# The lower part of a weight chunk is written over its raw chunk, and the raw ring has eight slots instead of four

## The chip, the cores and the metric

The kernel runs on all 8 cores of one Trainium2 chip. Each core takes 128 of the 1024 rows of the sequence and streams the whole set of weights from memory; the cores exchange nothing. The metric is the device time in microseconds of the slowest core.

## The reference

One layer of a hybrid block, D = 1024, all in float32 (biases, gains and the final norm left out here):

```python
u = rmsnorm(x)                                   # (1024, 1024)
b_a, c_a, x_a, z_a, val, gate, z_b, q, z_x, g_a, g_b, g_x = split(u @ w_in)   # 12 blocks of 1024 columns
y_a = (silu(z_a) * b_a * causal_dwconv3(c_a * x_a)) @ w_out_a
y_b = (silu(z_b) * silu(layernorm(causal_dwconv31(val * sigmoid(gate))))) @ w_out_b
k, v = split(rmsnorm(mem) @ w_kv)                # mem: 256 rows, 4 heads of 256
y_x = (silu(z_x) * softmax(q k^T / 16) v) @ w_out_x
h = x + (sigmoid(g_a) * y_a + sigmoid(g_b) * y_b + sigmoid(g_x) * y_x) @ w_o
return rmsnorm(h)
```

## The kernel before

**Chunks.** The weights come as 72 chunks (0 to 71), each 128 partitions by 2048 float32, one contiguous megabyte. `CHUNK_ORDER` gives their order: 0 to 7 `gate`/`val` in turns, 8 to 15 `g_a` and `k`, 16 to 19 `v`, 20 to 27 `c_a`/`x_a` in turns, then four chunks each of `z_a` (28 to 31), `b_a` (to 35), `z_b` (to 39), `q` (to 43) and `z_x` (to 47), then `out_a`/`g_x` (48 to 55), `g_b`/`out_x` (to 63), `out_b` (to 67) and `o` (to 71).

**Split chunks.** 56 of them are split: ScalarE (ACT) rounds the raw chunk to `w_hi` (L537, counted by `hi_done`), VectorE (DVE) subtracts, `w_lo = raw - w_hi` (L774, `lo_done`), and TensorE (PE) multiplies 4 x 3 = 12 times: `w_hi` with the upper and the lower part of the rows (L1067, L1068), then `w_lo` with the upper part (L1073). The other 16 (`WHOLE`: `c_a`, `x_a`, `out_a`, `out_x`) are multiplied unsplit from `raw`, in float32 (L1131, L1089). When PE is through with a chunk it adds one to `chunk_done`.

**Slots.** There are 4 slots of `raw` (`RAW_SLOTS`), 4 of `w_hi` and 4 of `w_lo` (`SPLIT_SLOTS`), 8 KB a partition each. Two more places for raw chunks, `raw_after_a` and `raw_after_taps`, come free in mid-program; chunks 45 and 47 are the first in them. `raw_places` puts each chunk into the slot whose holder is oldest.

**Who waits for whom.** SyncE (SP) alone issues the loads, in the order of the chunks, so a load that waits holds up all behind it. A load into a used slot waits until DVE has subtracted its last holder (`lo_done`), or until PE has multiplied it if it was a whole chunk. Chunk 45 waits for `b_turned` and chunk 47 for `ln_squares_summed`, which free the two late places. ACT waits for the load and, for its `w_hi` slot, until PE has multiplied the split chunk four before. Each engine runs its own program in fixed order: ACT (`tile_ready`, `pair_ready`) rounds three chunks ahead of the one it then waits for, DVE (`split_to`) subtracts two or three ahead. Between them lie the taps of the long convolution (L523 on ACT, L747 and L763 on DVE), the layer norm (`ln_sum` L925, `ln_square_sum` L935, `ln_std` L662, the eight silus L667) and the evacuations of the products.

Of the kernel before, what the change touches and what calls it, by code (L numbers as in the profile page):

```python
# [15 lines left out]
P = 128  # L16
# [3 lines left out]
KB = D // P  # L20
# [19 lines left out]
CHUNK = CHUNK_KB * COLS  # L40
# [1 line left out]
PAIR = 2  # L42
PAIRS = KB // PAIR
PAIRED = ("gate", "val", "c_a", "x_a")
RAW_SLOTS = 4
SPLIT_SLOTS = 4


SOURCE = {"b_a": ("w_in", 0), "c_a": ("w_in", 1), "x_a": ("w_in", 2), "z_a": ("w_in", 3),
# [31 lines left out]
CHUNKS = len(CHUNK_ORDER)  # L81
# [5 lines left out]
SPLIT_AT = {c: m for m, c in enumerate(SPLIT_CHUNKS)}  # L87
# [5 lines left out]
def raw_places():  # L93

    places, holder, turns = [], {slot: None for slot in range(RAW_SLOTS)}, {}
    for c in range(CHUNKS):
        holder.update({RAW_SLOTS + i: None for i, first in enumerate(LATE_SLOTS) if c == first})
        slot = min(holder, key=lambda slot: -1 if holder[slot] is None else holder[slot])
# [6 lines left out]
RAW_PLACES = raw_places()  # L105
# [32 lines left out]
F32 = mybir.dt.float32  # L138
F32R = mybir.dt.float32r
# [10 lines left out]
def build(nc, x_own, x_halo, mem, weights, params, norm_gains, final_g, out):  # L150
# [3 lines left out]
    with ctx:  # L154
        place = [(nc.sbuf_base + 31) // 32 * 32]

        def sbuf(name, shape, dtype=F32, at=None):
            size = int(np.prod(shape[1:])) * 4
            offset = place[0] if at is None else at
            if at is None:  # L160
                place[0] += (size + 31) // 32 * 32
            return nc.alloc_sbuf_tensor_at(name, shape, dtype, offset=offset)
# [9 lines left out]
        block_bytes = D * 4  # L172


        raw = sbuf("raw", [P, RAW_SLOTS, CHUNK])
        w_hi = sbuf("w_hi", [P, SPLIT_SLOTS, CHUNK], F32R)
        w_lo = sbuf("w_lo", [P, SPLIT_SLOTS, CHUNK], F32R)


        ident = sbuf("ident", [P, P])  # L180
# [10 lines left out]
        u_hi = u_parts[:, :, 0:WIN]  # L191
# [4 lines left out]
        merged = sbuf("merged", [P, D])  # L196
        tap_products = sbuf("tap_products", [P, 2, KB, TOK], at=place[0])
        ln_work = sbuf("ln_work", [P, KB, TOK], at=place[0])
        raw_after_taps = sbuf("raw_after_taps", [P, CHUNK])


        at = region(4 * block_bytes + 128)
# [6 lines left out]
        after_cx = at + KB * WIN_A * 4  # L209
        conv_a = sbuf("conv_a", [P, KB, TOK], at=after_cx)  # L210
        gated_z_a = sbuf("gated_z_a", [P, D], at=after_cx + block_bytes)
        c_rows = sbuf("c_rows", [P, PAIR, WIN_A], at=after_cx + 2 * block_bytes)
        raw_after_a = sbuf("raw_after_a", [P, CHUNK], at=after_cx + block_bytes)
        y_b_hi = sbuf("y_b_hi", [P, KB, TOK], F32R, at=at)
        y_b_lo = sbuf("y_b_lo", [P, KB, TOK], F32R, at=at + block_bytes)


        at = region(5 * block_bytes)
# [18 lines left out]
        at = region(8 * block_bytes)  # L237
# [64 lines left out]
        def half(n):  # L302
            return slice(n * COLS, (n + 1) * COLS)
# [16 lines left out]
        def raw_chunk(c):  # L320

            slot = RAW_PLACES[c][0]
            return raw[:, slot, :] if slot < RAW_SLOTS else (raw_after_a, raw_after_taps)[slot - RAW_SLOTS][:]

        def wait_loaded(engine, c):
            slot, _, turn_in_slot = RAW_PLACES[c]
# [3 lines left out]
        first_half = slice(0, CHUNK // 2)  # L330
        second_half = slice(CHUNK // 2, CHUNK)
# [7 lines left out]
        hi_done = sem("hi_done")  # L339
        lo_done = sem("lo_done")  # L340
# [111 lines left out]
        @block.sync  # L452
        def _(sp):
            def load(c):
                slot, before, _ = RAW_PLACES[c]
                if before in SPLIT_AT:

                    sp.wait_ge(lo_done, SPLIT_AT[before] + 1)
                elif before is not None:

                    sp.wait_ge(chunk_done, before + 1)
                elif slot == RAW_SLOTS:

                    sp.wait_ge(b_turned, 2)
                elif slot > RAW_SLOTS:

                    sp.wait_ge(ln_squares_summed, 1)
                sp.dma_start(raw_chunk(c), weights[c]).then_inc(raw_loaded[slot], 16)

            sp.dma_start(x_res[:], x_own).then_inc(own_loaded, 16)  # L470
            sp.dma_start(halo_rows[0:HALO, :], x_halo).then_inc(halo_loaded, 16)
            sp.dma_start(gains[:], norm_gains).then_inc(gain_loaded, 16)

            sp.dma_start(raw[:, 0, first_half], weights[0][:, first_half]).then_inc(first_half_loaded, 16)
            sp.dma_start(raw[:, 0, second_half], weights[0][:, second_half]).then_inc(raw_loaded[0], 16)
            for c in range(1, RAW_SLOTS):
                load(c)

            for c in range(RAW_SLOTS, RAW_SLOTS + 2):
                load(c)  # L480
            for b in range(MB):
                sp.dma_start(mem_rows[:, b, :], mem[b * P:(b + 1) * P, :]).then_inc(mem_loaded[b], 16)
            load(RAW_SLOTS + 2)
            sp.dma_start(param[:], params).then_inc(param_loaded, 16)
            for c in range(RAW_SLOTS + 3, CHUNKS):
                load(c)

            sp.wait_ge(pv_done, 1)
            sp.dma_start(final_gain[:], final_g.to_broadcast([P, D])).then_inc(final_loaded, 16)
            for n in (1, 0):  # L490
                sp.wait_ge(out_ready[n], 1)
                sp.dma_start(out[:, half(n)], out_rows[:, half(n)]).then_inc(out_stored, 16)
            sp.wait_ge(out_stored, 2 * 16)
# [236 lines left out]
        def _(dve):  # L730
# [36 lines left out]
            def split_to(c):  # L767

                while split[0] <= min(c, CHUNKS - 1):
                    n = split[0]  # L770
                    if n in SPLIT_AT:
                        m = SPLIT_AT[n]
                        dve.wait_ge(hi_done, m + 1)
                        dve.tensor_tensor(w_lo[:, m % SPLIT_SLOTS, :], raw_chunk(n),  # L774
                                          w_hi[:, m % SPLIT_SLOTS, :].bitcast(F32), ALU.subtract).then_inc(lo_done, 1)
                    split[0] += 1
                    add_products(products_by(n) // KB - 1)
                    taps(conv_steps(n)[1])
# [10 lines left out]
            def low_part(low, source, high, ready, count, done):  # L789
                dve.wait_ge(ready, count)  # L790
                dve.tensor_tensor(low, source, high.bitcast(F32), ALU.subtract).then_inc(done, 1)
# [29 lines left out]
            for f in range(2):  # L821
                u_rest(f)
            dve.wait_ge(first_half_hi, 1)
            dve.tensor_tensor(w_lo[:, 0, first_half], raw[:, 0, first_half], w_hi[:, 0, first_half].bitcast(F32),
                              ALU.subtract)
            for f in range(2, KB // 2):
                u_rest(f)
            low_part(w_lo[:, 0, second_half], raw[:, 0, second_half], w_hi[:, 0, second_half], hi_done, 1, lo_done)
            split[0] = 1
            split_to(1)  # L830

# [145 lines left out]
            for h in range(HEADS):  # L977
                cols = slice(h * HEAD_DIM, (h + 1) * HEAD_DIM)
# [73 lines left out]
        def _(pe):  # L1052
            own = slice(HALO, WIN)

            def parts(c, k, cols):

                at = slice(k * COLS + cols.start, k * COLS + cols.stop)
                return w_hi[:, SPLIT_AT[c] % SPLIT_SLOTS, at], w_lo[:, SPLIT_AT[c] % SPLIT_SLOTS, at]

            def rows_product(kind, n, h, rows_hi, rows_lo, rows, into):  # L1060

# [38 lines left out]
            def pair_chunk(kind, j, before=None):  # L1100

                c = CHUNK_AT[(kind, *HALVES[j])]
                slot = SPLIT_AT[c] % SPLIT_SLOTS
                if before:
                    pe.wait_ge(first_half_hi, 1)
                else:
                    pe.wait_ge(hi_done, SPLIT_AT[c] + 1)
                for at in range(KB):
                    if before:
                        before(at)  # L1110
                    for b in range(PAIR):
                        cols = slice((at * PAIR + b) * P, (at * PAIR + b + 1) * P)
                        into = main[:, pair_banks(kind, j).start + b, 0:2 * WIN]
                        pe.matmul(into, w_hi[:, slot, cols], u_parts[:, at, :], start=at == 0, stop=False)  # L1114
                pe.wait_ge(lo_done, SPLIT_AT[c] + 1)
                for at in range(KB):
                    for b in range(PAIR):
                        cols = slice((at * PAIR + b) * P, (at * PAIR + b + 1) * P)
                        into = main[:, pair_banks(kind, j).start + b, 0:WIN]
                        last = pe.matmul(into, w_lo[:, slot, cols], u_hi[:, at, :], start=False, stop=at == KB - 1)  # L1120
                last.then_inc(chunk_done, 1)

            def whole_pair(kind, j):
# [183 lines left out]
            for h in range(HEADS):  # L1307
                for j in range(HEAD_KB):
                    at = h * HEAD_KB + j
                    pe.matmul(score[:, h, :], q_hi[:, at, :], k_hi[:, at, :], start=j == 0, stop=False)  # L1310
                    pe.matmul(score[:, h, :], q_hi[:, at, :], k_lo[:, at, :], start=False, stop=False)
                    last = pe.matmul(score[:, h, :], q_lo[:, at, :], k_hi[:, at, :], start=False, stop=j == HEAD_KB - 1)
# [20 lines left out]
            for h in range(HEADS):  # L1333
                cols = slice(h * HEAD_DIM, (h + 1) * HEAD_DIM)
                for b in range(MB):
                    pe.matmul(score[:, h, :], prob_hi[:, b, h, :], v_hi[:, b, cols], start=b == 0, stop=False)
                    pe.matmul(score[:, h, :], prob_hi[:, b, h, :], v_lo[:, b, cols], start=False, stop=False)
                    last = pe.matmul(score[:, h, :], prob_lo[:, b, h, :], v_hi[:, b, cols], start=False, stop=b == MB - 1)
# [94 lines left out]
```

## Time and profile before

| what | value |
|---|---|
| median of 3 runs | 292.9 us (292.67 to 293.17) |
| the profiled execution | 293.35 us |
| its slowest core, first to last instruction | core 3, 291.6 us (the eight: 287.2 to 291.6) |
| busy share on core 3 | PE 95%, DVE 78%, ACT 72% |
| moved by DMA on core 3 | 78.66 MB, 270 GB/s on average |

The time is about 1.8 us more than the span of the slowest core. PE's busy share counts modelled ends of pipelined matmuls, so small holes between them do not show in it. Chunk numbers do not stand in the trace; they follow from the order of the loads and of the matmuls.

### The profile page before, as it was taken

How to read it: one execution, taken by the hardware profiler on the slowest of the kernel's cores; microseconds unless marked ns; L12 is line 12 of the kernel's file. 1: busy time of each engine (PE TensorE's matmuls, PEld its weight loads, DVE VectorE, ACT ScalarE, POOL GpSimd, SP SyncE). 2: the span in 40 equal slices, each digit the busy share in tenths (PEclk: the TensorE clock that was granted, in tenths of full speed). 3: DMA queues.
4: the chain of work that ended last, by engine and by line, in shares of the span. 5: the costliest groups of instructions: out<-in, count | busy, mean ns of one | idle time of the engine just before them, and what ended most of it. 6: DMA issues, size and time to landing. Idle time of an engine off the chain costs nothing.

```text
span 291.6 us, 4075 instructions; the slowest of 8 cores (287.2 to 291.6 us)
## 1 busy us (share of the span) xinstructions
PE 277.6 (95%) x1554; PEld 230.4 (79%) x1554; DVE 227.0 (78%) x273; ACT 208.7 (72%) x332; POOL 0.7 (0%) x6
## 2 busy tenths in 40 slices
PE   8999999999999999999979989996999999999992
PEld 8899999898998889999657667764676687547892
DVE  1556988889999999996988899984644785259974
ACT  4657999799999497767987657889544942355553
POOL 0000000000000000000000000000000000000000
PEclk9879999999999999999999999999999999999997
DMA  5999999869856504988999999999977999789901
GB/s 156 306 321 327 332 289 337 210 221 307 265 218 219 203 11 156 298 290 287 291 308 353 339 324 324 324 334 348 361 281 278 276 289 319 275 318 288 321 15 72
DMA packets 11728, 78.66 MB, mean 270 GB/s; under 512 B 1439, under 2 KB 1567, under 8 KB 2621
## 3 DMA queue, kind: packets, MB, share of 16 engines
q1 hardware_dynamic: 11709, 78.41, 81.8%
q8 instruction: 12, 0.20, 0.3%
q14 instruction: 7, 0.06, 0.1%
HBM read 77.88 MB, written 0.52 MB: 269 GB/s over the span
## 4 chain that ended last, share of the span: by engine, by line
PE 70%; DMA 15%; DVE 7%; ACT 5%; issue 2%; SPq 0%; ACTq 0%; DVEq 0%
DMA raw<-weights 13%; PE main L1089 9%; PE main L1073 9%; PE main L1068 8%; PE main L1067 8%; PE main L1131 7%; PE main L1114 7%; PE main L1120 5%; DVE w_lo L774 5%; ACT w_hi L537 3%; PE main L1145 3%; PE main L1152 3%; PE main L1146 3%; DMA halo_rows<-x_halo 2%; PE turn L1159 1%
## 5 line engine op out<-in xcount | busy, mean ns | idle before, releaser
L774 DVE TENSOR_TENSOR w_lo<-raw,w_hi 128x2048 fp32r<-128x2048 f32 x47 | 107.0, 2286 | 20.3 <-ACT w_hi L537 20.2
L537 ACT ACTIVATE w_hi<-raw 128x2048 fp32r<-128x2048 f32 x47 | 89.7, 1915 | 30.9 <-DMA raw<-weights 29.8
L1067 PE MATMUL main<-w_hi,u_parts 128*128 128x512 f32 x128 | 52.8, 412 | 3.7 <-ACT w_hi L537 3.7
L523 ACT ACTIVATE tap_products<-glu,param 128x128 f32<-128x128 f32 x152 | 46.8, 395 | 7.7 <-DVE conv_b L747 7.6
L1068 PE MATMUL main<-w_hi,u_parts 128*128 128x512 f32 x128 | 50.5, 394 | 0.0
L1073 PE MATMUL main<-w_lo,u_parts 128*128 128x512 f32 x128 | 36.1, 404 | 2.3 <-DVE w_lo L774 2.2
L1067 PEld LDWEIGHTS main<-w_hi,u_parts 128*128 128x128 f32 x128 | 24.1, 188 | 11.3 <-ACT w_hi L537 5.1
L1073 PEld LDWEIGHTS main<-w_lo,u_parts 128*128 128x128 f32 x128 | 23.0, 188 | 11.6 <-DVE w_lo L774 7.1
L1131 PEld LDWEIGHTS main<-u,raw 128*128 128x128 f32 x256 | 28.8, 191 | 0.1
L1131 PE MATMUL main<-u,raw 128*128 128x130 f32 x256 | 28.8, 275 | 0.0
L1068 PEld LDWEIGHTS main<-w_hi,u_parts 128*128 128x128 f32 x128 | 24.1, 188 | 5.5 <-issue 0.7
L763 DVE SCALAR_TENSOR_TENSOR conv_b<-glu,param,conv_b 128x128 f32<-128x128 f32 x88 | 24.7, 347 | 1.4
L747 DVE TENSOR_TENSOR conv_b<-conv_b,tap_products 128x1024 f32<-128x1024 f32 x19 | 23.2, 1220 | 0.7
L1114 PE MATMUL main<-u_parts,w_hi 128*128 128x316 f32 x128 | 22.3, 331 | 0.1
L1114 PEld LDWEIGHTS main<-u_parts,w_hi 128*128 128x128 f32 x128 | 20.5, 206 | 0.3 <-issue 0.2
L1120 PE MATMUL main<-u_parts,w_lo 128*128 128x158 f32 x128 | 16.1, 282 | 0.0
L1120 PEld LDWEIGHTS main<-u_parts,w_lo 128*128 128x128 f32 x128 | 16.1, 202 | 0.0
L1145 PE MATMUL main<-mem_hi,w_hi 128*128 128x256 f32 x64 | 15.4, 281 | 0.0
L1146 PE MATMUL main<-mem_lo,w_hi 128*128 128x256 f32 x64 | 15.4, 281 | 0.0
L1089 PE MATMUL main<-raw,conv_a 128*128 128x512 f32 x32 | 14.4, 592 | 0.0
L774 DVE TENSOR_TENSOR w_lo<-raw_after_taps,w_hi 128x2048 fp32r<-128x2048 f32 x4 | 9.2, 2292 | 6.3 <-ACT w_hi L537 6.3
L1068 PE MATMUL main<-w_hi,mem_lo 128*128 128x512 f32 x32 | 12.6, 395 | 0.0
(187 smaller groups left out, 380.0 us busy)
## 6 DMA issues: line engine op xcount, KB each, us to landing
raw<-weights SPq DMA_DIRECT2D x61, 1024.0 KB, 7.9
raw_after_a<-weights SPq DMA_DIRECT2D x5, 1024.0 KB, 10.2
raw_after_taps<-weights SPq DMA_DIRECT2D x5, 1024.0 KB, 10.2
raw<-weights SPq DMA_DIRECT2D x2, 512.0 KB, 8.0
mem_rows<-mem SPq DMA_DIRECT2D x2, 512.0 KB, 10.2
x_res<-x_own SPq DMA_DIRECT2D x1, 512.0 KB, 4.7
final_gain<-final_g SPq DMA_DIRECT2D x1, 512.0 KB, 14.6
out<-out_rows SPq DMA_DIRECT2D x2, 256.0 KB, 2.2
```

The costliest lines, as they stand in the source:

```text
L523: act.activation(tap_products[:, tap % 2, c, :], window, ACT.Copy, scale=weight).then_inc(tap_multiplied, 1)
L537: act.activation(w_hi[:, m % SPLIT_SLOTS, :], raw_chunk(n), ACT.Copy).then_inc(hi_done, 1)
L763: dve.scalar_tensor_tensor(out=conv_b[:, c, :], in0=glu[:, c, tap:tap + TOK], scalar=param[:, at:at + 1], in1=conv_b[:, c, :], op0=ALU.mul ...
L774: dve.tensor_tensor(w_lo[:, m % SPLIT_SLOTS, :], raw_chunk(n), w_hi[:, m % SPLIT_SLOTS, :].bitcast(F32), ALU.subtract).then_inc(lo_done, 1)
L1067: pe.matmul(into, rows_hi[:, at, rows], hi, start=at == 0, stop=False)
L1068: pe.matmul(into, rows_lo[:, at, rows], hi, start=False, stop=False)
L1073: last = pe.matmul(into, rows_hi[:, at, rows], lo, start=False, stop=at == KB - 1)
L1089: last = pe.matmul(one_bank(kind, n), rows[:, at, :], raw_chunk(c)[:, k * COLS:(k + 1) * COLS], start=at == 0, stop=at == KB - 1)
L1114: pe.matmul(into, w_hi[:, slot, cols], u_parts[:, at, :], start=at == 0, stop=False)
L1120: last = pe.matmul(into, w_lo[:, slot, cols], u_hi[:, at, :], start=False, stop=at == KB - 1)
L1131: last = pe.matmul(into[:, b, :], raw_chunk(c)[:, cols], u[:, at, :], start=at == 0 and b == 0, stop=at == KB - 1 and b == PAIR - 1)
L1145: pe.matmul(into, hi, mem_hi[:, at, :], start=at == 0 and b % 2 == 0, stop=False)
```

## The change

`w_lo` is gone as a tensor of its own. `raw_low` is a second name, of the rounded type, for the same bytes as `raw`, and DVE writes the difference over the raw chunk that it reads. The 32 KB a partition that this frees go to `raw`, which now has 8 slots. As the raw slot now holds the lower part that PE reads, every load waits for `chunk_done` of the slot's last holder; none waits for `lo_done` any more. `w_hi` keeps its 4 slots. The loads of the memory rows stand behind chunk 5 as before (`MEMORY_AT`).

```diff
-RAW_SLOTS = 4
+RAW_SLOTS = 8
 SPLIT_SLOTS = 4
+MEMORY_AT = 6
...
+        raw_low = sbuf("raw_low", [P, RAW_SLOTS, CHUNK], F32R, at=place[0])
         raw = sbuf("raw", [P, RAW_SLOTS, CHUNK])
         w_hi = sbuf("w_hi", [P, SPLIT_SLOTS, CHUNK], F32R)
-        w_lo = sbuf("w_lo", [P, SPLIT_SLOTS, CHUNK], F32R)
...
+        def w_lo(c):
+
+            slot = RAW_PLACES[c][0]
+            return raw_low[:, slot, :] if slot < RAW_SLOTS else (raw_low_after_a, raw_low_after_taps)[slot - RAW_SLOTS][:]
...
                 slot, before, _ = RAW_PLACES[c]
-                if before in SPLIT_AT:
-
-                    sp.wait_ge(lo_done, SPLIT_AT[before] + 1)
-                elif before is not None:
-
+                if before is not None:
                     sp.wait_ge(chunk_done, before + 1)
...
-            for c in range(1, RAW_SLOTS):
-                load(c)
-
-            for c in range(RAW_SLOTS, RAW_SLOTS + 2):
+            for c in range(1, MEMORY_AT):
                 load(c)
...
-                        dve.tensor_tensor(w_lo[:, m % SPLIT_SLOTS, :], raw_chunk(n),
+                        dve.tensor_tensor(w_lo(n), raw_chunk(n),
                                           w_hi[:, m % SPLIT_SLOTS, :].bitcast(F32), ALU.subtract).then_inc(lo_done, 1)
...
-                return w_hi[:, SPLIT_AT[c] % SPLIT_SLOTS, at], w_lo[:, SPLIT_AT[c] % SPLIT_SLOTS, at]
+                return w_hi[:, SPLIT_AT[c] % SPLIT_SLOTS, at], w_lo(c)[:, at]
```

No instruction is added, removed or moved on PE, ACT or DVE. What differs is what SP's loads wait for. Here is SP's program before, from the start to the load of chunk 47 (L468 are the loads of whole chunks, x17 stands for chunks 7 to 23, x8 for 24 to 31, x13 for 32 to 44):

```order
L474 DMA raw<-weights 128x1024
L475 DMA raw<-weights 128x1024
L468 DMA raw<-weights 128x2048 x3
L468 DMA raw<-weights 128x2048 [waits lo_done] x2
L482 DMA mem_rows<-mem 128x1024 x2
L468 DMA raw<-weights 128x2048 [waits lo_done]
L484 DMA param<-params 128x296
L468 DMA raw<-weights 128x2048 [waits lo_done] x17
L468 DMA raw<-weights 128x2048 [waits chunk_done] x8
L468 DMA raw<-weights 128x2048 [waits lo_done] x13
L468 DMA raw_after_a<-weights 128x2048 [waits b_turned]
L468 DMA raw<-weights 128x2048 [waits lo_done]
```

Then follows the load of chunk 47, which waits for `ln_squares_summed`. And here the same stretch of SP's program in the changed kernel (L472 are the loads of whole chunks, x37 stands for 8 to 44):

```order
L478 DMA raw<-weights 128x1024
L479 DMA raw<-weights 128x1024
L472 DMA raw<-weights 128x2048 x5
L483 DMA mem_rows<-mem 128x1024 x2
L472 DMA raw<-weights 128x2048
L485 DMA param<-params 128x296
L472 DMA raw<-weights 128x2048
L472 DMA raw<-weights 128x2048 [waits chunk_done] x37
L472 DMA raw_after_a<-weights 128x2048 [waits b_turned]
L472 DMA raw<-weights 128x2048 [waits chunk_done]
L472 DMA raw_after_taps<-weights 128x2048 [waits ln_squares_summed]
```

Chunks 4 to 7 now wait for nothing, chunks 8 to 44 each for PE's end of the chunk eight before; the two loads that wait for the late places keep their own waits and their places in the order.

DVE's program in the changed kernel, from the last subtraction ahead of the layer norm's second sum to that of chunk 47, is this:

```order
L775 TENSOR_TENSOR raw_low<-raw,w_hi 128x2048 [waits hi_done]
L936 TENSOR_REDUCE ln_square_sum<-ln_work 128x128 [waits ln_squared]
L775 TENSOR_TENSOR raw_low<-raw,w_hi 128x2048 [waits hi_done] x2
L940 RECIPROCAL ln_rstd<-ln_std 128x128 [waits ln_root]
L943 TENSOR_TENSOR conv_b<-conv_b,ln_rstd 128x1024 [waits ln_centered,ln_rstd_done]
L775 TENSOR_TENSOR raw_low_after_a<-raw_after_a,w_hi 128x2048 [waits hi_done]
L775 TENSOR_TENSOR raw_low<-raw,w_hi 128x2048 [waits hi_done]
L775 TENSOR_TENSOR raw_low_after_taps<-raw_after_taps,w_hi 128x2048 [waits hi_done]
```

It is that of before with `raw_low` for `w_lo` and line numbers higher by one; nothing has moved there.

## Rows read from the trace of the kernel before

**Rows 1.** Page of core 3, 40 slices of 7.29 us: PE busy, DMA rate.

```profile
PE   8999999999999999999979989996999999999992
...
GB/s 156 306 321 327 332 289 337 210 221 307 265 218 219 203 11 156 298 290 287 291 308 353 339 324 324 324 334 348 361 281 278 276 289 319 275 318 288 321 15 72
```

**Rows 2.** Busy time in stretches of core 3, the first row names the columns.

```profile
core 3: us, PE busy (x) PEld busy (x) DVE busy (x) ACT busy (x) POOL busy (x), PEclk, DMA share, GB/s
0.00:15.00 15.00, 13.59 (x79) 12.90 (x80) 5.83 (x18) 7.53 (x17) 0.70 (x6) 0.90 0.77 234
...
84.30:106.69 22.39, 22.39 (x98) 18.02 (x97) 21.75 (x37) 18.61 (x50) 0.00 (x0) 1.00 0.48 169
106.70:135.40 28.70, 28.70 (x258) 28.70 (x257) 25.73 (x59) 21.20 (x63) 0.00 (x0) 1.00 0.71 234
135.40:204.50 69.10, 61.98 (x261) 45.39 (x260) 60.39 (x47) 55.23 (x59) 0.00 (x0) 1.00 0.99 324
140.00:150.00 10.00, 8.79 (x35) 6.17 (x35) 9.60 (x11) 9.46 (x13) 0.00 (x0) 1.00 1.00 292
150.00:200.00 50.00, 45.07 (x192) 33.22 (x190) 42.81 (x28) 38.12 (x35) 0.00 (x0) 1.00 0.99 331
204.50:291.60 87.10, 81.68 (x363) 58.46 (x360) 54.17 (x51) 44.29 (x49) 0.00 (x0) 0.98 0.77 257
```

**Rows 3.** Waits between 135.4 and 204.5 us: total, times, longest.

```profile
ACT w_hi L537 <- DMA raw<-weights: 13.2, 14, 2.1
DVE w_lo L774 <- ACT w_hi L537: 10.4, 9, 4.5
```

**Rows 4.** Chain that ended last, 127 to 206 us: start, length, what.

```profile
128.35 7.64 DMA raw<-weights
...
140.28 10.74 DMA raw<-weights
...
180.18 11.81 DMA raw<-weights
...
204.29 0.44 PE turn L1159 x4
```

**Rows 5.** ACT in order of time, 128 to 202 us.

```profile
131.96 1.91 ACT L537 ACTIVATE w_hi<-raw 128x2048 fp32r<-128x2048 f32 x1 [2.70 <-DMA raw<-weights]
...
193.84 0.57 ACT L664 ACTIVATE q_rows<-main 128x512 f32<-128x512 f32 x1
194.43 1.28 ACT L667 ACT_TABLE_LOAD   x1
195.72 3.19 ACT L667 ACTIVATE conv_b<-conv_b,param 128x128 f32<-128x128 f32 x8
```

**Rows 6.** DVE in order of time: where it waits first, and chunk 47.

```profile
131.80 0.35 DVE L763 SCALAR_TENSOR_TENSOR conv_b<-glu,param,conv_b 128x128 f32<-128x128 f32 x1
...
182.87 2.00 DVE L935 TENSOR_REDUCE ln_square_sum<-ln_work 128x128 f32<-128x1024 f32 x1
...
200.74 2.29 DVE L774 TENSOR_TENSOR w_lo<-raw_after_taps,w_hi 128x2048 fp32r<-128x2048 f32 x1 [4.49 <-ACT w_hi L537]
```

**Rows 7.** The weight loads, L468: issue to landing.

```profile
DMA to landing us min/median/max: 4.8/8.1/17.0
```

**Rows 8.** SP's waits: total, times, longest.

```profile
SPq L468 <- DVE w_lo L774: 137.0, 41, 6.6
```

**Rows 9.** DVE operations of half a chunk: chunk 0's, and one written in place.

```profile
L824 DVE TENSOR_TENSOR w_lo<-raw,w_hi x1: 1212/1212/1212, 12.5 to 12.5; 128x1024 fp32r<-128x1024 f32 x1
L747 DVE TENSOR_TENSOR conv_b<-conv_b,tap_products 128x1024 f32<-128x1024 f32 x19 | 23.2, 1220 | 0.7
```

**Rows 10.** ACT at the start: the rounding of chunk 1.

```profile
14.96 1.91 ACT L537 ACTIVATE w_hi<-raw 128x2048 fp32r<-128x2048 f32 x1 [1.11 <-DMA raw<-weights]
```

**Rows 11.** Spans of the cores.

```profile
core 3: 291.6 us, clock 0.983
core 5: 287.2 us, clock 0.991
```

More of the change, by code:

```diff
@@ L198, in build @@
         ln_work = sbuf("ln_work", [P, KB, TOK], at=place[0])
+        raw_low_after_taps = sbuf("raw_low_after_taps", [P, CHUNK], F32R, at=place[0])
         raw_after_taps = sbuf("raw_after_taps", [P, CHUNK])
@@ L213, in build @@
         raw_after_a = sbuf("raw_after_a", [P, CHUNK], at=after_cx + block_bytes)
+        raw_low_after_a = sbuf("raw_low_after_a", [P, CHUNK], F32R, at=after_cx + block_bytes)
         y_b_hi = sbuf("y_b_hi", [P, KB, TOK], F32R, at=at)
@@ L482, in _ @@
                 sp.dma_start(mem_rows[:, b, :], mem[b * P:(b + 1) * P, :]).then_inc(mem_loaded[b], 16)
-            load(RAW_SLOTS + 2)
+            load(MEMORY_AT)
             sp.dma_start(param[:], params).then_inc(param_loaded, 16)
-            for c in range(RAW_SLOTS + 3, CHUNKS):
+            for c in range(MEMORY_AT + 1, CHUNKS):
                 load(c)
@@ L823, in _ @@
             dve.wait_ge(first_half_hi, 1)
-            dve.tensor_tensor(w_lo[:, 0, first_half], raw[:, 0, first_half], w_hi[:, 0, first_half].bitcast(F32),
+            dve.tensor_tensor(w_lo(0)[:, first_half], raw[:, 0, first_half], w_hi[:, 0, first_half].bitcast(F32),
                               ALU.subtract)
@@ L827, in _ @@
                 u_rest(f)
-            low_part(w_lo[:, 0, second_half], raw[:, 0, second_half], w_hi[:, 0, second_half], hi_done, 1, lo_done)
+            low_part(w_lo(0)[:, second_half], raw[:, 0, second_half], w_hi[:, 0, second_half], hi_done, 1, lo_done)
             split[0] = 1
@@ L1119, in pair_chunk @@
                         into = main[:, pair_banks(kind, j).start + b, 0:WIN]
-                        last = pe.matmul(into, w_lo[:, slot, cols], u_hi[:, at, :], start=False, stop=at == KB - 1)
+                        last = pe.matmul(into, w_lo(c)[:, cols], u_hi[:, at, :], start=False, stop=at == KB - 1)
                 last.then_inc(chunk_done, 1)
```

## Prediction, written before the changed kernel ran

> **What bounds the kernel now.** I read the page first. After the first slice PE shows holes in the 21st, 24th and 28th alone, between 146 and 204 us, and the last; the DMA rate falls to 11 GB/s in the 15th, some 40 us ahead of them [rows 1]. The busy time in stretches places them: PE is full from 84.3 to 135.4 us, idle for 69.10 - 61.98 = 7.1 us between 135.4 and 204.5, and from there busy for 81.68 us, that is without a hole to its last matmul at 286 [rows 2]. In that middle stretch DMA is busy 0.99 of the time, in the one before only 0.71, in the one before that 0.48. It is chunks 28 to 47, all split. There ACT waits 13.2 us for loads and DVE 10.4 us for ACT [rows 3]. The chain says why: load, rounding, subtraction, then the next load into that slot, issued at 128.35, 140.28 and so on [rows 4]. SP waits 137.0 us in 41 waits for subtractions [rows 8]. So the weight stream, let go too late by a ring of four, is the bound of chunks 28 to 47, and of them alone.
>
> How much PE alone would need there: 96 matmuls of `v` fill 22.39 us [rows 2], 0.233 us each, so a split chunk is 12 x 0.233 = 2.80 us. Twenty make 56.0; four groups of transposes at 0.44 [rows 4] and the two sums of the layer norm, about 0.3 each, add 2.4. From 135.2, where chunk 27 lets go, PE could end at 193.6; it ends at 204.73 [rows 4]. 11 us are the ceiling.
>
> **The change part by part.**
>
> *The loads move.* `c_a` and `x_a` take 28.70 / 8 = 3.59 us a chunk [rows 2]. Chunk 29 was issued at 128.35; now it waits for the end of chunk 21, at 106.7 + 2 x 3.59 = 113.9, so 14 us earlier. Chunks 28 to 35 are issued every 3.59 us up to 135.4. From 36 on the issues follow PE, one every 2.80 us, and the stream takes 1.049 MB at 331 GB/s = 3.17 us a chunk (at the 292 GB/s of 140 to 150 us 3.59) [rows 2], so it falls behind. Chunk 35 lands at 135.4 + 4.8 = 140.2 [rows 7]; chunk 44 at 140.2 + 9 x 3.17 = 168.7 (at worst 172.5). ACT cannot use it before PE has multiplied chunk 40, which frees the `w_hi` slot: 135.2 + 13 x 2.80 + 1.5 = 173.1 at the earliest. So the stream is in time even at the slow rate; it would be late above (173.1 - 140.2) / 9 = 3.66 us a chunk, or 287 GB/s, if PE ran without a hole, and above 3.8 at the pace worked out below.
>
> *The two late places keep their waits.* Chunk 45 is issued when both halves of `gated_z_a` are turned, after chunk 39, near 170, and lands by 176; ACT wants it only after the layer norm's root, near 182. The load of 47 waits for `ln_square_sum`, near 180, lands near 185 and is wanted near 191. Behind it on SP stand 48 and on, wanted from 196. All in time.
>
> *What is late next: DVE and ACT.* This sets the size. DVE has 60.39 us of work in the stretch [rows 2], more than PE's 58.4. It gets to its first wait at 131.80 + 0.35 = 132.15 and ends chunk 47's subtraction at 203.03 [rows 6]; of these 70.9 us it is idle for 10.4 [rows 3]. Without any wait it would end at 192.6: the floor. One wait stays, and it is ACT's fixed order. The second sum ended at 184.87 [rows 6]. Of DVE's idle time 4.49 us lie ahead of chunk 47 [rows 6], nearly all of the other 5.9 before that sum, so it ends at 179, or 180 with what following each engine's order leaves between instructions. Then follow PE's sum (0.4), the root with a table load (1.28, as the other one, and about 0.4), the roundings of 45 and 46 (2 x 1.92), `q_rows` 0.57, a table load 1.28, eight silus 3.19, the rounding of 47 at 1.91 [rows 5] and its subtraction 2.29 [rows 6]. That is 15.1 us: 195.1 instead of 203.03, 7.9 earlier. Behind it PE needs the same as before. **8 us come off.** As a check, ACT now rounds chunk 28 at 131.96 - 2.70 = 129.3 [rows 5], DVE subtracts it from 132.15 to 134.4 and PE, at chunk 27 until 135.4, does not feel it; taking each engine's list on with these durations, PE stands still 0.3 and 0.6 us at chunks 32 and 33 and 1.1 at 45, each time for the subtraction.
>
> *The early part.* To 135 us PE has no hole [rows 1, 2], so earlier loads bring nothing. Nothing.
>
> *The subtraction in place.* No row shows exactly this. Half a chunk into another tensor took 1212 ns, an addition of the same size written over its own input 1220 ns [rows 9]: 8 ns, or 16 a chunk, 0.3 us over twenty. From below 0, from above 0.3; I take 0.
>
> *The tail.* From 204.7 on PE is full up to its last matmul [rows 2], and the loads of 48 to 71 wait for chunks eight to ten before, done long ago: all are earlier than before. It moves as a block, and neither gives nor takes.
>
> *Sum.* 293.35 - 8.0 = 285.35 for the profiled execution (its span 291.6 to 283.6). The median is 0.45 below that execution: 292.9 - 8.0 = **284.9 us**. Core 3 stays slowest: core 5, at 287.2 [rows 11], has less to gain, as it lost less in the stretch.
>
> **The rivals.**
>
> *The stream stays the bound.* PE at 2.80 us a chunk asks for 375 GB/s, and no stretch shows more than 361 [rows 1]. What the change gives is a lead of eight chunks, and it is eaten. Against it: at 3.17 us only 0.37 us a chunk is lost from 36 on. If the eight cores' denser traffic held the stream to 4.0 us a chunk (262 GB/s; the lowest rate among the slices of the tail is 276 [rows 1]), chunk 44 would land at 176.2 and the rest 1.2 us later each, until 47 is some 4 late: 289. The page HBM Reference of the Trainium skill (Specifications) gives a core about 358 GB/s where both cores of a pair stream. By that figure, as an estimate, a chunk takes 2.93 us and 44 lands at 166.6: the stream would still be slower than PE, so the rule speaks for this rival's loss, but makes it 0.13 us a chunk. The trace's 331 is below it, and I go by the trace.
>
> *DVE and ACT give back more.* DVE is left with 0 to 2 us of room over 60. If each of the dozen handovers around layer norm and gates cost 0.2 more, 2.5 us are given back: 287.4.
>
> *No change.* The chain's DMA steps could hide a second bound of equal length, a DVE that cannot run faster. But of its 10.4 idle us all end on ACT, which itself waited for loads. 292.9.
>
> *Slower: the in-place subtraction costs.* If reading and writing the same bytes slowed it, every one of 56 would pay. In the stretch DVE is the tight engine, so 8.0 / 20 = 0.40 us each, 2.29 to 2.69, cancels the gain, and above that the kernel is slower; at 0.6 us it is 12 - 8 = 4 slower: 296.9. Against it stand the 8 ns [rows 9].
>
> A further danger is at the start: five more megabytes are queued before chunk 1 has landed. If the engines served them in turns, chunk 1 would land late. But 234 GB/s x 15 us = 3.5 MB were moved by 15 us [rows 2], 2.8 MB stand in the queue up to chunk 1's end, and it was there at 14.96 with two megabytes queued behind it [rows 10]: served nearly in order. The page DMA: Bandwidth & Descriptors of the Trainium skill (Queues, rings and completion order) says that an engine takes descriptors up in ring order, though completion may be out of order. In turns, chunk 1 would come after about 8 MB, 10 us late, and the time would be near 295; I fold this into the slower cases.
>
> **How the numbers follow.** Forecast (its own range 282.5 to 286.5) 0.70; stream 0.10; DVE and ACT 0.10; no change 0.04; slower 0.06. The floor of DVE, 10.4 us, gives 282.5 as the low end. To leave out no more than 2 in 10 the range takes in the second rival and part of the first, up to 288.5. A measurement of this kernel tells about 0.2% (0.6 us) from no change. Faster: 0.90, same 0.04, slower 0.06.
>
> **What would show it.** Right: chunk 28's load issued near 110 us, ACT's waits for loads in the middle stretch near 0 instead of 13.2 us, DVE idle there for some 2 us, the first matmul of `out_a` near 196.5, the subtraction at 2.29 us. Wrong: ACT still waiting for loads (stream), holes of PE ended by subtractions of more than 3 us in all (DVE), a longer subtraction, or a tail longer than 87 us.

## The result, and the profile after

| | before | changed |
|---|---|---|
| median of 10 runs each | 293.12 us | 283.17 us |
| range | 292.67 to 294.95 | 282.70 to 284.10 |
| span of the slowest core, profiled | core 3, 291.6 us | core 2, 281.5 us |

The ratio is 0.9656, 95% interval 0.9638 to 0.9674: 10 us faster, where 8 were forecast (284.9 us, 282.5 to 288.5). The eight cores have also drawn together. In some executions of several of these kernels, the one before among them, cores of a die show a lower granted clock and take longer (once 302 us at 0.93 beside 290 at 0.99), and the ratios here leave such executions out.

Spans and clocks of the changed kernel, to be held against [rows 11]:

```profile
core 2: 281.5 us, clock 0.987
core 5: 280.4 us, clock 0.994
core 7: 279.7 us, clock 0.989
```

Busy time in stretches of core 2. The third stretch here ends at 196 us and holds chunks 28 to 47, as the one to 204.5 did in [rows 2]:

```profile
core 2: us, PE busy (x) PEld busy (x) DVE busy (x) ACT busy (x) POOL busy (x), PEclk, DMA share, GB/s
84.30:106.69 22.39, 22.39 (x100) 18.10 (x99) 21.75 (x36) 18.57 (x49) 0.00 (x0) 1.00 0.54 188
106.70:135.40 28.70, 28.70 (x256) 28.61 (x256) 27.48 (x65) 24.29 (x69) 0.00 (x0) 1.00 0.86 275
135.40:196.00 60.60, 59.72 (x263) 46.97 (x262) 58.52 (x41) 51.64 (x53) 0.00 (x0) 1.00 0.89 296
196.00:281.50 85.50, 80.13 (x357) 57.62 (x355) 53.01 (x51) 43.14 (x47) 0.00 (x0) 1.00 0.76 264
```

DMA has moved forward: 275 GB/s during `c_a` and `x_a` instead of 234, and it is no longer full behind. PE has 0.9 us without work in the stretch instead of 7.1, and DVE is busy for 58.5 of 60.6 us. The waits of the stretch (us in all, times, longest), for [rows 3]:

```profile
ACT w_hi L538 <- DMA raw<-weights: 1.4, 1, 1.4
DVE raw_low L775 <- ACT w_hi L538: 1.4, 1, 1.4
DVE raw_low_after_taps L775 <- ACT w_hi L538: 0.7, 1, 0.7
```

ACT's 13.2 us for loads have become 1.4, for one load, that of chunk 49 behind the stretch. DVE's 10.4 us have become 2.1, and 1.4 of these are for chunk 49 as well: for chunks 28 to 47 it waits 0.7 us. SP's issues of chunks 28, 45, 46 and 47 and those queued behind it:

```profile
109.96 0.33 SPq L472 DMA_DIRECT2D raw<-weights  x1
...
170.09 0.33 SPq L472 DMA_DIRECT2D raw_after_a<-weights  x1
170.47 0.43 SPq L472 DMA_DIRECT2D raw<-weights  x1
178.22 0.33 SPq L472 DMA_DIRECT2D raw_after_taps<-weights  x1
178.59 6.20 SPq L472 DMA_DIRECT2D raw<-weights  x7
```

DVE in order of time (three subtractions in a row, the layer norm's second sum, chunk 47), for [rows 6]:

```profile
148.70 6.68 DVE L775 TENSOR_TENSOR raw_low<-raw,w_hi 128x2048 fp32r<-128x2048 f32 x3
...
176.20 1.99 DVE L936 TENSOR_REDUCE ln_square_sum<-ln_work 128x128 f32<-128x1024 f32 x1
...
189.78 2.29 DVE L775 TENSOR_TENSOR raw_low_after_taps<-raw_after_taps,w_hi 128x2048 fp32r<-128x2048 f32 x1 [0.66 <-ACT w_hi L538]
```

ACT from the layer norm's root on, for [rows 5]:

```profile
176.29 1.28 ACT L663 ACT_TABLE_LOAD   x1
178.77 0.37 ACT L663 ACTIVATE ln_std<-main,eps 128x128 f32<-128x128 f32 x1 [1.20 <-PE main L1291]
...
184.75 3.19 ACT L668 ACTIVATE conv_b<-conv_b,param 128x128 f32<-128x128 f32 x8 [0.22 <-DVE conv_b L943]
```

PE's one hole for DVE that is worth the name (chunk 45), the last product of chunk 47's upper part and the products of its lower part, which follow without a wait, and the first product of chunk 48:

```profile
186.97 1.19 PE L1074 MATMUL main<-raw_low_after_a,u_parts 128*128 128x512 f32 x4 [0.68 <-DVE raw_low_after_a L775]
...
192.86 0.39 PE L1069 MATMUL main<-w_hi,u_parts 128*128 128x512 f32 x1
193.09 1.14 PE L1074 MATMUL main<-raw_low_after_taps,u_parts 128*128 128x512 f32 x4
...
194.50 1.02 PE L1090 MATMUL main<-raw,conv_a 128*128 128x512 f32 x2
```

The subtraction in place (duration least/median/most, in ns):

```profile
L775 DVE TENSOR_TENSOR raw_low<-raw,w_hi x49: 2277/2283/2293, 17.2 to 270.1; 128x2048 fp32r<-128x2048 f32 x49
```

**Where the 10.1 us of span came from.** Chunk 28's first product starts at 134.72 instead of 135.23, so 0.5 us lie ahead of the stretch. From there to chunk 48's first product it is 59.8 us instead of 69.3 (204.56 before): 9.5 us. From there to the end it is 87.0 us in both. These are two different cores, but the others say the same: the stretch takes 66.1 to 69.7 us on the eight cores before and 59.2 to 59.8 in the changed kernel, the part behind it 87.0 to 87.6 and 87.0 to 87.3. Chunk 28 starts at 133.7 to 135.2 us before and at 132.9 to 134.7 after, so the 0.5 us ahead of the stretch are no more than the cores differ among themselves there. The change is in chunks 28 to 47, as forecast.

### The profile page after: what moved, and what is told of

Same layout as the page of the kernel before. It is cut to its first block, busy times and chain, and to the rows that moved or that the text cites. A ratio compares the mean times of both kernels' runs of the same rounds, so it can differ in the third digit from the quotient of the medians.

```text
span 281.5 us, 4075 instructions; the slowest of 8 cores (279.7 to 281.5 us)
## 1 busy us (share of the span) xinstructions
PE 273.4 (97%) x1554; PEld 230.7 (82%) x1554; DVE 226.3 (80%) x273; ACT 207.6 (74%) x332; POOL 0.7 (0%) x6
## 4 chain that ended last, share of the span: by engine, by line
PE 32%; DVE 19%; issue 2%; ACT 1%; DVEq 0%; ACTq 0%
DVE raw_low L775 12%; PE main L1090 10%; PE main L1074 6%; PE main L1069 5%; PE main L1068 5%; DVE conv_b L748 1%; PE turn L1160 1%; DVE conv_a L899 1%; DVE raw_low_after_a L775 1%; DVE ln_sum L926 1%; DVE ln_square_sum L936 1%; PE main L1177 1%; PE main L1172 1%; PE main L1171 1%; DVE conv_a L921 0%
## 5 line engine op out<-in xcount | busy, mean ns | idle before, releaser
L775 DVE TENSOR_TENSOR raw_low<-raw,w_hi 128x2048 fp32r<-128x2048 f32 x49 | 111.2, 2285 | 16.8 <-ACT w_hi L538 16.8
L538 ACT ACTIVATE w_hi<-raw 128x2048 fp32r<-128x2048 f32 x49 | 93.0, 1912 | 19.9 <-DMA raw<-weights 10.9
L1074 PE MATMUL main<-raw_low,u_parts 128*128 128x512 f32 x112 | 30.9, 397 | 0.2 <-DVE raw_low L775 0.2
L1074 PEld LDWEIGHTS main<-raw_low,u_parts 128*128 128x128 f32 x112 | 20.8, 188 | 5.9 <-DVE raw_low L775 1.2
L1121 PEld LDWEIGHTS main<-u_parts,raw_low 128*128 128x128 f32 x128 | 15.9, 199 | 0.0
L1121 PE MATMUL main<-u_parts,raw_low 128*128 128x158 f32 x128 | 15.9, 279 | 0.0
L1090 PE MATMUL main<-raw,y_x_t 128*128 128x512 f32 x32 | 14.1, 592 | 0.0
```

What stands on the lines that cost most here:

```text
L538: act.activation(w_hi[:, m % SPLIT_SLOTS, :], raw_chunk(n), ACT.Copy).then_inc(hi_done, 1)
L775: dve.tensor_tensor(w_lo(n), raw_chunk(n), w_hi[:, m % SPLIT_SLOTS, :].bitcast(F32), ALU.subtract).then_inc(lo_done, 1)
L1074: last = pe.matmul(into, rows_hi[:, at, rows], lo, start=False, stop=at == KB - 1)
L1090: last = pe.matmul(one_bank(kind, n), rows[:, at, :], raw_chunk(c)[:, k * COLS:(k + 1) * COLS], start=at == 0, stop=at == KB - 1)
L1121: last = pe.matmul(into, w_lo(c)[:, cols], u_hi[:, at, :], start=False, stop=at == KB - 1)
```

## The experiments

Each is the kernel named with one edit. Times are given by the ratio to the kernel before, run on the same chip; 0.9656 is the changed kernel, and 1% is 2.9 us.

**hold_all: eight slots, old issue times.** In SP's `load`, with `HELD = range(4, CHUNKS)` and `OLD_HOLDERS` the holders of a ring of four:

```diff
                 slot, before, _ = RAW_PLACES[c]
+                old = OLD_HOLDERS[c]
+                if c in HELD and old is not None:
+                    if old in SPLIT_AT:
+                        sp.wait_ge(lo_done, SPLIT_AT[old] + 1)
+                    else:
+                        sp.wait_ge(chunk_done, old + 1)
                 if before is not None:
```

> The changed kernel, but each load from chunk 4 on also waits for what it waited for before (the subtraction of the chunk four before, or its last matmul where it was a whole chunk). Eight slots and the subtraction in place stay. Theory of the early loads: the whole gain is the time at which loads are issued, so it falls back to the time of the kernel before, 293.1 us (292.5 to 294), with ACT waiting some 13 us for loads between chunks 28 and 47. Rival, the gain has another source (the addresses, the subtraction in place, fewer semaphore waits of SP on DVE): it stays near 283.2 us.

Measured 1.0011 (0.9989 to 1.0033). The waits between 135.4 and 204 us (L559 is the rounding there):

```profile
ACT w_hi L559 <- DMA raw<-weights: 14.0, 14, 2.0
```

The whole gain is undone by issue times alone. Addresses, the subtraction in place and SP's other semaphore bring nothing that can be told from noise.

**hold_early and hold_late: the same wait for some chunks alone.**

```diff
-HELD = range(4, CHUNKS)
+HELD = range(24, 36)      # hold_early;  hold_late: range(36, 48)
```

> As the changed kernel, but the loads of chunks 24 to 35 alone wait also for what they waited for before; from 36 on they are issued at the end of the chunk eight before. Theory of the lead (what counts is the stock of landed chunks that is built up during c_a and x_a): PE loses what it lost before up to chunk 35, about 3.8 us, and the stream, issued in a burst afterwards, catches up but for 1 us: 287 to 288.5 us. Rival, what counts is the rule by which loads are let go during chunks 36 to 47: under 285 us.

Measured 0.9943 (0.9913 to 0.9973), 291.4 us: of the gain, 1.7 us are left, less than either view had it (287 to 288.5, under 285). The burst did not catch up. Its waits between 135.4 and 204 us:

```profile
ACT w_hi L559 <- DMA raw<-weights: 11.6, 15, 1.4
```

and its engines' busy time from 150 to 190 us:

```profile
150.00:190.00 40.00, 37.69 (x161) 28.41 (x162) 36.72 (x25) 29.90 (x22) 0.00 (x0) 1.00 1.00 340
```

DMA is full for these 40 us at 340 GB/s (last column), 3.1 us a chunk, and ACT still waits for load after load. Once PE is in the run of split chunks at 2.80 us each, the stream has nothing spare: what was not fetched during `c_a` and `x_a` is not made good before the stretch ends.

> As the changed kernel, but the loads of chunks 36 to 47 alone wait also for the subtraction of the chunk four before. Theory of the lead: the stock built up until chunk 35 carries some chunks, then each load comes about 3 chunks (8 us) later than in the changed kernel and load, rounding and subtraction of every fourth chunk hang together at 11 to 13 us, 3.0 to 3.2 us a chunk instead of 2.8: 286 to 289 us. Rival, the early stock alone carries the stretch: under 284.2 us.

Measured 0.9868 (0.9844 to 0.9892), 289.2 us, at the upper edge of what was expected. While the issues are held back, PE lives on the stock, and DMA stands nearly still; then both work, and it is too late:

```profile
140.00:150.00 10.00, 10.00 (x45) 8.10 (x44) 10.00 (x14) 9.97 (x12) 0.00 (x0) 1.00 0.12 36
150.00:190.00 40.00, 37.40 (x160) 28.11 (x160) 36.81 (x23) 26.71 (x20) 0.00 (x0) 1.00 0.99 325
```

So holding the first twelve loads undoes 8.2 us of the 10, holding the next twelve 6.0. The two overlap, and both are needed: the stock, and the release that keeps it.

**slots6 and slots4: how deep the ring must be.**

```diff
-RAW_SLOTS = 8
+RAW_SLOTS = 6      # slots4: 4
```

> The changed kernel with six raw slots instead of eight (loads wait for the end of the chunk six before). Theory of the lead: a chunk is issued two chunks of PE (5.6 us) ahead of the moment at which ACT can round it; a load takes at least 4.8 us and the stream falls behind by 0.37 us a chunk, so it is a little late from about chunk 38 on: 285.5 us (284 to 288). Rival, any ring deeper than before is enough: 283.2 us. Rival, the subtraction's release was worth as much as two slots: 290 us or more.

Measured 0.9715 (0.9682 to 0.9748), 284.8 us: 1.7 us lost, near the 2.3 expected and within its range. DMA stays full, where with eight slots it had room:

```profile
135.40:196.00 60.60, 58.45 (x257) 45.85 (x256) 57.02 (x41) 50.70 (x52) 0.00 (x0) 1.00 0.99 334
```

> The changed kernel with four raw slots instead of eight, so that the subtraction in place is kept and the ring is as deep as before, but each slot is free only when TensorE has multiplied the chunk and not already when VectorE has subtracted it. Theory of the lead: a load is issued at the end of the chunk four before, that is at the very moment at which its w_hi slot comes free, so no load is hidden behind more than three chunks; load (5 to 8 us), rounding 1.9 and the multiplication 2.8 of every fourth chunk hang together: slower than the kernel before by 2 to 4%, 299 to 305 us. Rival, the place of the release makes no difference: 293 us.

No ratio is given, as it would rest on a single run: 299.21 us beside 293.18, the shortest of the kernel before on that chip. That is 2% slower, at the lower edge of the expectation. ACT waits 38.8 us for loads in all; the second line is the kernel before:

```profile
ACT w_hi L538 <- DMA raw<-weights: 38.8, 29, 8.7
ACT w_hi L537 <- DMA raw<-weights: 29.8, 22, 6.8
```

Core 1, the slowest here, took 290.6 us before and 297.4 now. Of these 6.8 us, 3.6 lie ahead of chunk 28 (it starts at 137.9 instead of 134.2) and 3.1 in chunks 28 to 47. So far as one run shows, writing in place alone, without the deeper ring, costs: the slot is held until PE is through.

**dve_more_after and dve_more_before: is DVE the next bound?** The same edit in both kernels, `stat` being made wider for it:

```diff
                         m = SPLIT_AT[n]
+                        if 28 <= n < 48:
+                            dve.tensor_reduce(stat[:, 40 + n - 28:41 + n - 28], param[:], AX.X, ALU.add)
                         dve.wait_ge(hi_done, m + 1)
```

> The changed kernel with one more operation on VectorE ahead of each subtraction of chunks 28 to 47, a sum over the 296 columns of the parameters into a column that nobody reads (about 0.35 us, 20 of them, 7 us). Theory: with the stream in time VectorE is the full engine of the stretch (58.5 us busy of 60.6), so nearly all of it shows: 289 us (288 to 290.5). Rival, TensorE alone is the bound there and VectorE follows with room: under 285 us.

> The kernel before with the same 20 operations on VectorE. Theory: there VectorE is idle for 10.4 us in the stretch, waiting for roundings that wait for loads, and the new operations stand ahead of those waits, so most of the 7 us is hidden: 295 us (293.5 to 296.5). Rival, VectorE was already as much a bound as the stream: 299 us or more.

Measured 0.9855 (0.9821 to 0.9890) against 0.9656, so 5.8 us more; and 0.9998 (0.9969 to 1.0028) in the kernel before, where 2 us more had been expected and nothing shows (0.9 us either way). The added operation took more than I had put down, 454 ns instead of 350, so 9 us for the twenty. The added operation in dve_more_after, 135.4 to 202 us (busy time, mean ns of one, idle time before them):

```profile
L775 DVE TENSOR_REDUCE stat<-param 128x1 f32<-128x296 f32 x19 | 8.6, 454 | 0.0
```

and PE's waits for DVE's subtractions in the same stretch (us in all, times, longest), the second at chunk 45, where it was 0.7 in the changed kernel:

```profile
PE main L1076 <- DVE raw_low L777: 2.7, 5, 0.7
PE main L1076 <- DVE raw_low_after_a L777: 1.4, 1, 1.4
```

Before, the 9 us vanished in DVE's idle 10.4 us, as far as the time tells; now about two thirds show. DVE had been idle for the stream's sake, and with the stream in time it is the full engine, with PE right beside it: about 3 us of 9 could still be hidden.

**ring_alone: without the two late places.** `LATE_SLOTS = ()`.

> The changed kernel without the two late places: chunks 45 and 47 go into the ring of eight, so SyncE no longer waits for b_turned and ln_squares_summed; all loads wait for the end of the chunk eight before. Theory: those two waits cost nothing (45 and 47 land before they are wanted), and the two places bring nothing behind them either: 283.2 us (282.7 to 283.8). Rival, the load that waits for the layer norm holds up 48 to 53 and with them the rounding of 49: up to 1 us faster.

Measured 0.9639 (0.9608 to 0.9670), not to be told from the changed kernel, as expected; the rival's gain of up to 1 us is not excluded. The two loads that keep their own waits cost nothing that can be measured, and the two places are no longer needed.

**outx_split_after: less work for PE in the tail.** `out_x` leaves `WHOLE`; its rows are split into `q_hi` and `q_lo`, which are free by then:

```diff
+            for n in range(2):
+                low_part(flat(q_lo, n), turn[:, n, :], flat(q_hi, n), y_x_copied, n + 1, y_x_lo_done)
...
-            whole_part("out_x", 1, 0, y_x_t)
-            whole_part("out_x", 1, 1, y_x_t)
+            part("out_x", 1, 0, q_hi, q_lo, slice(0, TOK))
+            part("out_x", 1, 1, q_hi, q_lo, slice(0, TOK))
```

> The changed kernel with the four out_x chunks split like most others (rounded, subtracted, 12 products of 0.233 us instead of four float32 ones, 2.80 us of TensorE instead of 3.44), which adds four roundings on ScalarE, four subtractions on VectorE, and the lower part of the attention rows. Theory: behind chunk 47 TensorE is the bound and ScalarE and VectorE have room (VectorE busy 53 of 85 us), so about 4 x 0.64 = 2.6 us come off: 280.9 us (280.3 to 282.3). Rival, VectorE's fixed order gives it back: 283 us or more.

Measured 0.9618 (0.9584 to 0.9651), 281.9 us: within the range, but 1.1 us below the changed kernel where 2.6 were expected, and the intervals of the two touch. PE saved its time, then waited at the first transposes of the merged rows:

```profile
260.15 0.66 PE L1164 MATMUL turn<-ident,merged 128*128 128x128 f32 x4 [1.44 <-DVE merged L1020]
```

**outx_split_reordered and reordered_alone: the merges earlier in DVE's order.**

```diff
-            split_to(end_of("out_b", 1))
+            split_to(CHUNK_AT["out_b", 1, 0])
             merge_b(0)
-            split_to(end_of("out_b", 1) + 1)
+            split_to(end_of("out_b", 1))
             merged_rest(0)
-            split_to(end_of("out_b", 1) + 2)
+            split_to(end_of("out_b", 1) + 1)
             merge_b(1)
+            split_to(end_of("out_b", 1) + 2)
```

> The kernel with out_x split, and in VectorE's fixed order at the end each merge of the halves and the lower part of the merged rows stand one subtraction earlier. In outx_split_after 1.4 us of TensorE were lost at the transposes of the merged rows, which waited for a merge that stood behind the subtraction of chunk 67. Theory (TensorE is the bound and the loss was VectorE's order alone): those 1.4 us come back, and 0.6 may be lost again at the last chunks: 0.5 to 1.4 us under outx_split_after, 1.5 to 2.5 us under the changed kernel, about 281.3 us. Rival (VectorE is full in the tail, so another order only moves the hole): within 0.4 us of outx_split_after.

> The changed kernel with that other order of VectorE at the end and out_x multiplied whole as before. Theory: there no transpose waits for the merge, so nothing is to be gained: 283.2 us within 0.4. Rival: the order alone gives 1 us or more, and the split of out_x nothing.

Measured 0.9628 (0.9524 to 0.9733) and 0.9700 (0.9620 to 0.9781), too wide to tell either from the changed kernel. The stretch from chunk 48's first product to the end tells more. It takes 87.0 to 87.3 us on the eight cores of the changed kernel, 86.4 to 86.8 in outx_split_after, 86.1 to 86.3 in outx_split_reordered, and 88.4 to 88.8 on six cores of reordered_alone (90.9 and 91.0 on the two with a mean granted clock of 0.975). The wait of 1.44 us is gone, and two others stand in its place, one of 0.36 us for a subtraction and this one (outx_split_reordered, core 0):

```profile
267.82 0.50 PE L1073 MATMUL main<-w_hi,merged_hi 128*128 128x512 f32 x1 [0.65 <-DVE merged_lo L793]
```

So the order mostly moved the hole, as the rival said: 1.44 us became 1.01. Alone it costs about 1.4 us in this stretch, where I had expected nothing; PE's waits on core 0 account for 0.84 of them, and where the rest comes from stays open:

```profile
266.98 0.74 PE L1178 MATMUL main<-raw_low,merged_hi 128*128 128x256 f32 x4 [0.19 <-DVE raw_low L775]
269.78 0.50 PE L1069 MATMUL main<-w_hi,merged_hi 128*128 128x512 f32 x1 [0.65 <-DVE merged_lo L792]
```

The split of `out_x` shortens the tail by 0.5 us, with the new order by 0.9. In the whole time no version is shown to beat the changed kernel.

## Why the prediction was right, and where its size was off

*The bound of the kernel before* was right: chunks 28 to 47, loads let go too late. hold_all shows it, at 1.0011.

*The loads move*: right. Chunk 28 was issued at 109.96 us (forecast: near 110), 45 at 170.09 (near 170), 47 at 178.22 (near 180); no load of the stretch was late. They landed a little later than forecast, as each took 6 to 10 us from issue to landing and not 4.8: chunk 35 at 142.0 us (140.2), chunk 44 at 170.2 (168.7). With 3.17 us a chunk the stock of eight was worked out as enough, with 4 us to spare at chunk 44; slots6 shows that six fall short by 1.7 us.

*What is late next, DVE and ACT*: DVE is right, the size is not, and the path at the end is not either. This is the mis-sized term: 8 us forecast, 9.5 measured from chunk 28 to 48. It has three parts; times in the changed trace are 0.5 us ahead. The layer norm's second sum was put at 180 (179.5 on this clock) and ended at 178.2: I had added 1 us to the sum of DVE's idle time for what lies between instructions, but subtractions follow each other every 2.2 us (6.68 for three), closer than their 2.28, and the plain sum of idle times, 179, had been right. Then 15.1 us were forecast to the end of chunk 47's subtraction and 13.9 measured (192.07 - 178.2): the table load of 1.28 us for the root stood at 176.29, ahead of ACT's wait, not behind it. Against these 2.5 us, 0.9 were lost: PE needed 2.4 us behind that subtraction and not 1.5, for it was itself only at the upper part of chunk 47 then.

So the path that the sum of 15.1 us follows, by ACT's root, silus and rounding to chunk 47's subtraction, did not end the stretch: PE last waited at chunk 45, 0.68 us up to 186.97, and took the lower part of chunk 47 at 193.09, 1.0 us after its subtraction was done. DVE up to chunk 45 and PE from there on set the time. The forecast had put chunk 47's subtraction 2.5 us above DVE's floor without any wait (192.6, or 192.1 on this clock); it ended at that floor, 192.07. That a sum along another path came out within 2 us is in part luck, as the two paths ended within about 1 us of each other.

The holes worked out for chunks 32, 33 and 45 (0.3, 0.6 and 1.1 us) were of the right kind, but too large: 0.9 us in all. By the signs named ahead of time, ACT's waits for loads are gone, DVE waited 0.7 us and not some 2, and `out_a` began at 194.5, not near 196.5. dve_more_after shows that DVE is the engine that now matters, with PE close to it.

*The early part and the tail*: right, nothing and 87.0 us as before. (The lowest rate in the tail of [rows 1] is 275 GB/s, not 276; nothing turns on it.)

*The subtraction in place*: right, 2283 ns against 2284 before.

*The rivals.* The stream as bound did not come true at 296 GB/s, but hold_early and slots6 show how near it is: in the first it ran at 340 GB/s and was late all the same. DVE and ACT giving back more went the other way. The slower case had no ground: in place costs nothing. The start did not suffer from five more megabytes queued: chunk 1 landed at 15.24 us against 14.93 before, where the prediction put it some 10 us later if the loads were served in turns.

*The slowest core.* I kept core 3 as the slowest, at 283.6; it came to 280.3, and core 2 was slowest at 281.5. With the stretch at 59.2 to 59.8 us on every core, what is left between them is mostly how early chunk 28 starts, and the 0.5 us that this adds to the 9.5 was no part of the forecast. Core 5, which I said had less to gain, gained 6.8 us, and the cores now lie within 1.8 us instead of 4.4.

## What to carry to other kernels

When a run of cheap chunks asks more of the weight stream than it can give, what counts is the stock fetched in the dear stretch ahead of it: find where DMA stands idle just ahead of the holes (11 GB/s here, some 40 us earlier), and ask what holds the loads there. A buffer written in place is held longer, and pays only if the slots that it frees make the ring deeper by more than that: here eight slots gave 10 us, six 8.3, and four, in the one run, lost about 6. Size what comes off by the idle time of the engine that is next in line, 10.4 us on DVE here, rather than by the bound's own ceiling, and in a fixed order take out what an engine can do ahead of its wait.

## What the runs showed of the hardware

A float32 subtraction on VectorE that writes over one of its inputs takes as long as one that does not (2283 and 2284 ns for 2048 columns, in 49 and 47 instances). With a deep queue of 1 MB loads and all eight cores streaming, the stream of a core held 340 GB/s over 40 us in hold_early, and 350 in the tail of the changed kernel (core 2, last column):

```profile
203.40:243.40 40.00, 40.00 (x171) 28.03 (x170) 23.80 (x22) 21.68 (x27) 0.00 (x0) 1.00 1.00 350
```

The page HBM Reference of the Trainium skill (Specifications) gives about 358 as the share of a core where both of a pair stream. The traces agree in so far as no stretch of 40 us, on any core of any run here, came above 350.
